# Block products that run on across the down tiles, four plain tiles, and a norm root on five columns

## What was changed

Four plain tiles in place of three, and passes of 5, 4, 4, 4 and 5 tiles. The block products run on across a pass's end: the first tile of the next pass makes A11, S2 and A12 with the older tile's A22 and S4 among them, then the eight down tiles of the pass before run, then come its S3 and S1 and the products of the next tile. The feed-forward norm's sums of squares are taken per token into five columns of 128 tokens, root and reciprocal are taken on these, and two matmuls with a diagonal matrix spread them to all partitions in PSUM, where VectorE reads them. The normed rows' differences go from GpSimd to VectorE with double buffers; h_hi of the residual goes from VectorE to ScalarE; and the first two tiles of layer 1 run one after the other. The diff, cut to its core:

```diff
-FF_PASSES = [5, 5, 4, 4, 4]
-FF_LEAD = 3
+FF_PASSES = [5, 4, 4, 4, 5]
+FF_LEAD = 4
...
+def turn_of(i):
+
+    for p in range(1, len(FF_PASSES)):
+        if i == pass_pairs(p)[0]:
+            return p - 1
+    return None
+
...
+            def next_high(n, c):
+                act.activation(h_hi[:, c, :], xT[:, c, :], ACT.Copy, scale=g_norm[:, n, c:c + 1]).then_inc(s_hhi, 1)
...
+            def lead_root(l):
+
+                act.wait_ge(s_warm, l * 4 + 3)
+                act.activation(warm[:, :], eps[:, :], ACT.Sqrt).then_inc(s_warm, 1)
+                act.wait_ge(stat_done, l * 4 + 4)
+                sqt.fire(act.activation(rstd5[:, :], psU[:, 1, 0:T // P], ACT.Sqrt, bias=eps[:, 0:1], scale=1.0 / D_MODEL))
+                act.wait_ge(s_lead_spread, l + 1)
+                act.activation(two(rstd[:, :]), psS[:, :, 0:HALF], ACT.Copy).then_inc(s_lead_copied, 1)
+                high(l, UNIT_FF + 2)
...
+            def cycle(l, i):
+
+                turn, last = turn_of(i), i == PAIRS - 1
+                if i > 0:
+                    p1_copy(l, i)
+                    part_high(l, i, S1)
+                    part_high(l, i, A22)
+                if turn is not None:
+                    high(l, UNIT_DOWN + KD * turn, cols=FF_PASSES[turn] * P)
+                elif not last:
+                    part_high(l, i + 1, A11)
+                if i > 0:
+                    part_high(l, i, S4)
+                    silu_second(l, i - 1)
+                    act_high(l, i - 1)
+                silu_first(l, i)
+                if turn is not None:
+                    for c in range(1, KD):
+                        high(l, UNIT_DOWN + KD * turn + c, cols=FF_PASSES[turn] * P)
+                    part_high(l, i + 1, A11)
+                if not last:
+                    part_high(l, i + 1, S2)
+                    part_high(l, i + 1, A12)
+                    part_high(l, i + 1, S3)
+                else:
+                    for c in range(2):
+                        high(l, UNIT_DOWN + KD * (len(FF_PASSES) - 1) + c, cols=FF_PASSES[-1] * P)
+                    silu_second(l, i)
+                    act_high(l, i)
...
                     tile_free(m)
                     passes(tile_ + s, s, [(k, hi[:, k, :], lo[:, k, :]) for k in range(n_k)], True, last_wait)
 
+            def token_sums(src, first, last_, start, stop):
+
+                for j in range(first, last_):
+                    out = pe.matmul(psU[:, 1, j:j + 1], src[:, j * P:(j + 1) * P], ones[:, 0:1], start=start and j == first,
+                                    stop=stop, skip_group_check=True)
+                return out
+
             def first_pair(l, unit, tile_, h_seen, sums):
 
 
...
                     unit_ready(l * UNITS + (unit + s))
                     tile_free(l * TILES + (tile_ + s))
                     for k in range(KD):
-                        if s == 0 and k == KD - 2:
+                        if s == 0 and k == KD - 3:
                             pe.wait_ge(s_xsum, sums)
-                            reduce_sum(sum_x, psS)
+                            token_sums(sum_x, 0, T // P, True, True).then_inc(stat_done, 1)
+                        if s == 0 and k == KD - 1:
+                            pe.wait_ge(s_lead_diag, l + 1)
+                            for half in range(2):
+                                last = pe.matmul(psS[:, half, 0:HALF], ones[:, :], lead_diag[:, half * HALF:(half + 1) * HALF],
+                                                 start=True, stop=True)
+                            last.then_inc(s_lead_spread, 1)
                         if s == 0:
                             pe.wait_ge(s_h, h_seen + (k + 1))
                         for w, x, s0, s1 in ((w_hi, h_hi, k == 0, False), (w_hi, h_lo, False, False), (w_lo, h_hi, False, k == KD - 1)):
...
 
             def lead_pair(l, h_seen):
 
-                for k in range(KD + LEAD):
+                lag = LEAD if l == 0 else KD
+                for k in range(KD + lag):
                     if k < KD:
                         lead_block(l, 0, k, h_seen)
-                    if k >= LEAD:
-                        lead_block(l, 1, k - LEAD, h_seen)
+                    if k >= lag:
+                        lead_block(l, 1, k - lag, h_seen)
 
...
+            def down(l, p):
+
+                unit, tile_ = UNIT_DOWN + KD * p, TILE_DOWN + KD * p
+                seen = l * (D_FF // P) + sum(FF_PASSES[:p + 1])
+                wait_alone(pe, s_act, seen - 1)
+                whole = p < len(FF_PASSES) - 1 or l < DEPTH - 1
+                with pe.Fori(0, KD // 2 - (0 if whole else 1)) as i:
+                    pair(l, i, unit, tile_, act_hi, act_lo, FF_PASSES[p], (s_act, seen))
+                if not whole:
+                    last_tiles(l, unit + KD - 2, tile_ + KD - 2, FF_PASSES[p])
+
...
-                if o == A11 and now >= 1:
-
-                    pe.wait_ge(s_silu_a, now - 1 if i and bank_set(i - 1) != y else now)
-                    if now >= 2 or i == 0 or bank_set(i - 1) == y:
-                        pe.wait_ge(s_last_two, now - 1 if i and bank_set(i - 1) != y else now)
+                if o == A11 and i == 0:
+
+                    pe.wait_ge(s_evac, l * TILES + (CREDIT + TILE_DOWN - 1))
+                    if now:
+                        pe.wait_ge(s_silu_a, now)
+                        pe.wait_ge(s_last_two, now)
+                elif o == A11 and now >= 2:
+                    pe.wait_ge(s_silu_a, now - 1)
+                    pe.wait_ge(s_last_two, now - 1)
+                    if y == 0:
+                        pe.wait_ge(s_evac, l * TILES + (CREDIT + TILE_DOWN + KD * sum(1 for j in range(i) if turn_of(j) is not None)))
+                elif o == S1 and i == 0:
+                    pe.wait_ge(s_evac, l * TILES + (CREDIT + TILE_DOWN))
...
-                for p, n in enumerate(FF_PASSES):
-                    pairs = pass_pairs(p)
-                    unit, tile_ = UNIT_DOWN + KD * p, TILE_DOWN + KD * p
-                    for i in pairs:
-                        if i < pairs[0] + 2:
-
-                            pe.wait_ge(s_evac, l * TILES + (CREDIT + tile_ - (1 if i == pairs[0] else 0)))
-                        product(l, i, A11)
-                        if i > pairs[0]:
-                            product(l, i - 1, A22)
-                        product(l, i, S2)
-                        if i > pairs[0]:
-                            product(l, i - 1, S4)
-                        product(l, i, A12)
-                        product(l, i, S3)
-                        if i == pairs[0]:
-                            pe.wait_ge(s_evac, l * TILES + (CREDIT + tile_))
-                        product(l, i, S1)
-                    product(l, pairs[-1], A22)
-                    product(l, pairs[-1], S4)
-                    if len(pairs) > 1:
-                        pe.wait_ge(s_last_two, l * PAIRS + pairs[-1])
-                    seen = l * (D_FF // P) + sum(FF_PASSES[:p + 1])
-                    wait_alone(pe, s_act, seen - 1)
-                    whole = p < len(FF_PASSES) - 1 or l < DEPTH - 1
-                    with pe.Fori(0, KD // 2 - (0 if whole else 1)) as i:
-                        pair(l, i, unit, tile_, act_hi, act_lo, n, (s_act, seen))
-                    if not whole:
-                        last_tiles(l, unit + KD - 2, tile_ + KD - 2, n)
-
...
+                for i in range(PAIRS):
+                    product(l, i, A11)
+                    if i > 0:
+                        product(l, i - 1, A22)
+                    product(l, i, S2)
+                    if i > 0:
+                        product(l, i - 1, S4)
+                    product(l, i, A12)
+                    if turn_of(i) is not None:
+                        pe.wait_ge(s_silu_a, l * PAIRS + i)
+                        pe.wait_ge(s_last_two, l * PAIRS + i)
+                        down(l, turn_of(i))
+                    product(l, i, S3)
+                    product(l, i, S1)
+                product(l, PAIRS - 1, A22)
+                product(l, PAIRS - 1, S4)
+                down(l, len(FF_PASSES) - 1)
...
+            def mix_rows(l, k):
+
+                n, src, dst = (l * KH + k) * 3, rows[k % 2], mixed[k % 2]
+                dve.wait_ge(s_norm, (l * KH + k) * 2 + 2)
+                if k >= 2:
+                    dve.wait_ge(s_nlo, nlo_count(l, k - 2, 4))
+                dve.tensor_tensor(dst[:, :, :].rearrange("p (a b) t -> p b a t", b=2)[:, 0],
+                                  src[:, :, :].rearrange("p (a b) t -> p b a t", b=2)[:, 1], src[:, 0:2, :], ALU.subtract).then_inc(s_mixed, 1)
+                dve.wait_ge(s_mixed, n + 1)
+                dve.tensor_tensor(dst[:, 1, :], src[:, 3, :], dst[:, 0, :], ALU.subtract).then_inc(s_mixed, 1)
+                dve.wait_ge(s_mixed, n + 2)
+                dve.tensor_tensor(dst[:, 3, :], src[:, 2, :], dst[:, 1, :], ALU.subtract).then_inc(s_mixed, 1)
+
...
+            def lead_root(l):
+
```

(207 more changed lines are left out.)

205 lines of the change are left out of this document (61 added, 144 removed).

## What the kernel has to compute

```python
def rmsnorm(x, g):
    x32 = x.astype(jnp.float32)
    y = x32 * lax.rsqrt(jnp.mean(x32 * x32, axis=-1, keepdims=True) + EPS)
    return (y * g.astype(jnp.float32)).astype(x.dtype)
...
        mixed = jax.nn.sigmoid(ga) * oa + jax.nn.sigmoid(gb) * ob
        x = x + mixed @ w_out[l]
        h = rmsnorm(x, g_ffn[l])
        x = x + (jax.nn.silu(h @ w_gate[l]) * (h @ w_up[l])) @ w_down[l]
```

## Where the time went without the edit

| what | before |
|---|---|
| time, median of 3 runs | 1886.18 us (1882.91 to 1887.8) |
| profiled execution, its own time | 1885.44 us |
| span of that execution | 1883.7 us |
| granted TensorE clock, mean | 0.987 |
| busy: PE / PEld | 1782.7 us (95%) / 1703.1 us (90%) |
| busy: DVE / ACT / POOL | 1106.5 us (59%) / 689.1 us (37%) / 534.1 us (28%) |

### Profiler output for the unedited kernel

The page is one execution under the profiler, slowest core; times in us unless marked ns, Lnnn a source line. Parts: engine busy times, 40 slices in busy tenths (PEclk is TensorE's granted clock), DMA queues, the critical chain, the costliest instruction groups (busy, mean ns, idle before and its releaser), DMA issues.

```text
span 1883.7 us, 31342 instructions
## 1 busy us (share of the span) xinstructions
PE 1782.7 (95%) x12078; PEld 1703.1 (90%) x12078; DVE 1106.5 (59%) x1686; ACT 689.1 (37%) x1389; POOL 534.1 (28%) x301
## 2 busy tenths in 40 slices
PE   6999999999899999999889999999997999999997
PEld 6898887999889999999889888779997999999997
DVE  4564455476674746556736543545766757556565
ACT  4244345412332423334321543453123334233344
POOL 1322321233442422323023223112335322323130
PEclk9999999999999999999999999999999999999999
DMA  5223522442113131222221235134421222212212
GB/s 186 86 72 113 143 73 84 136 162 78 47 64 114 48 109 58 100 68 68 68 79 68 78 118 129 55 117 142 141 71 56 80 88 74 95 62 73 91 55 90
DMA packets 63787, 171.24 MB, mean 91 GB/s; under 512 B 8120, under 2 KB 13912, under 8 KB 63512
## 3 DMA queue, kind: packets, MB, share of 16 engines
q1 hardware_dynamic: 62808, 167.73, 27.3%
q10 hardware_dynamic: 864, 1.97, 0.3%
HBM read 151.03 MB, written 19.43 MB: 90 GB/s over the span
## 4 chain that ended last, share of the span: by engine, by line
PE 79%; DVE 7%; ACT 4%; issue 3%; POOL 3%; DMA 2%; SPq 1%; POOLq 0%; DVEq 0%; ACTq 0%
PE acc L1460 31%; PE acc L1319 11%; PE acc L1497 11%; PE psU L1497 9%; PE psS L1497 4%; PE psU L1270 1%; PE psU L1284 1%; PE acc L1249 1%; POOL w_lo L685 1%; DMA w_raw<-in_w 1%; PE acc L1409 1%; PE psU L1299 1%; DVE s_lo L1919 1%; DVE a_lo L1919 1%; ACT pT L927 1%
## 5 line engine op out<-in xcount | busy, mean ns | idle before, releaser
L685 POOL TENSOR_TENSOR w_lo<-w_raw,w_hi 128x1024 fp32r<-128x1024 f32 x102 | 249.6, 2447 | 752.4 <-ACT w_hi L753 752.4
L753 ACT ACTIVATE w_hi<-w_raw 128x1024 fp32r<-128x1024 f32 (+2 forms) x190 | 169.8, 894 | 446.3 <-PE acc L1460 399.0
L722 POOL TENSOR_TENSOR s_raw<-w_raw 128x512 f32<-128x512 f32 x76 | 111.5, 1467 | 475.0 <-DMA w_raw<-in_w_pairs 355.2
L1460 PE MATMUL acc<-act_hi,w_hi 128*128 128x320 f32 x696 | 160.7, 312 | 16.4 <-DVE act_lo L1968 11.8
L1460 PE MATMUL acc<-act_hi,w_lo 128*128 128x320 f32 x696 | 158.6, 309 | 0.0
L1460 PE MATMUL acc<-act_lo,w_hi 128*128 128x320 f32 x696 | 158.6, 309 | 0.0
L2221 DVE TENSOR_TENSOR xT<-acc,xT 128x640 f32<-128x640 f32 x88 | 72.4, 823 | 141.8 <-PE acc L1460 141.7
L1319 PE MATMUL acc<-h_hi,w_hi 128*128 128x320 f32 x512 | 137.2, 349 | 1.2 <-DVE gate L1893 1.2
L1919 DVE TENSOR_TENSOR s_lo<-s_raw,s_hi 128x512 fp32r<-128x512 f32 x152 | 113.0, 758 | 41.6 <-ACT s_hi L773 41.4
L1460 PEld LDWEIGHTS acc<-act_hi,w_hi 128*128 128x128 f32 x696 | 115.6, 188 | 21.5 <-DVE act_lo L1968 14.5
L1460 PE MATMUL acc<-h_hi,w_hi 128*128 128x320 f32 x448 | 109.6, 327 | 25.9 <-POOL w_lo L690 11.0
(11 more groups left out here) (336 smaller groups left out, 4745.3 us busy)
## 6 DMA issues: line engine op xcount, KB each, us to landing
w_raw<-in_w SPq DMA_DIRECT2D x112, 512.0 KB, 3.5
w_raw<-in_w_pairs SPq DMA_DIRECT2D x76, 512.0 KB, 3.8
w_raw<-in_w SPq DMA_DIRECT2D x48, 256.0 KB, 2.6
gates<-gate SPq DMA_DIRECT2D x32, 320.0 KB, 2.2
tmp<-gates SPq DMA_DIRECT2D x32, 320.0 KB, 3.2
w_raw<-in_w SPq DMA_DIRECT2D x32, 320.0 KB, 2.8
cb_t<-in_cb_t SPq DMA_DIRECT2D x16, 256.0 KB, 3.1
cb_v<-in_cb_v SPq DMA_DIRECT2D x16, 256.0 KB, 2.8
```

What stands on the lines that cost most here:

```text
L685: pool.tensor_tensor(w_lo[:, s, :], w_raw[:, s, :], w_hi[:, s, :], ALU.subtract).then_inc(s_w_lo, 1)
L722: pool.tensor_tensor(part_raw[o][:, :], x, y, op).then_inc(s_sum, 1)
L753: act.activation(w_hi[:, slot, 0:cols], w_raw[:, slot, 0:cols], ACT.Copy).then_inc(s_w_hi, 1)
L1460: last = pe.matmul(acc[:, m % 2, half, 0:HALF], w, x[:, half * HALF:(half + 1) * HALF], start=s0, stop=s1)
```

## Expected

TensorE was taken to bound the kernel, with gains where it stands idle or runs at half clock. Sum: 1886 - 29 (lead stages) - 3 (pass ends) - 4 (layer 1's start) + 4 (added matmuls) = 1854 us, range 1841 to 1868.

## On the chip

Run time went down by 1.8%.

The changed kernel takes 1852.45 us, the median of 4 runs (1849.45 to 1854.47), against 1886.22 us before: a ratio of 0.9822, with a 95% interval from 0.9803 to 0.9841. Forecast were 1854 us, 1841 to 1868.

What follows compares the result with a forecast made beforehand.

Steps and rivals of the forecast that it cites:

- The lead stage: Plain tiles of both layers' feed-forward parts: some 36 us lost to idle TensorE and slow clock, 29 us expected back.
- The five-column root: Feed-forward norm: 4.17 us reciprocal of 128x640 shrinks to five columns, for a diagonal product and two matmuls, 1 us each.
- GpSimd's differences: Lead stage: differences move to VectorE, so GpSimd's weight subtractions no longer queue behind them; 11.0 us waited in four places.
- The fourth plain tile: Four plain tiles, about 56 us, give VectorE's 33 us before the first block operand room; added matmuls cost 3.6 us.
- The ends of the passes: Ends of passes: one more product covers TensorE's 11.8 us act_lo wait, w_lo 1.3 us late at eight turns; 3 us net.
- Layer 1's start: First two tiles in sequence, second one's weights wanted later: of 4.5 us idle and 3.3 us clock, 4 us back.

## Looking back

### Why the prediction was right in the sum, and where its steps failed

**The main cause.** The kernel is 33.8 us faster (1886.22 to 1852.45 us), and most of this comes from the lead stage of each feed-forward part, the plain tiles during which the operands of the block products are made: TensorE waits there far less for the other engines. The preparation of the operands (norm on five columns, row differences on VectorE, h_hi on ScalarE, layer 1's first tiles in sequence), put alone into the kernel before, gave 1864.09 us, and the fourth plain tile on top of it, with its passes of 5, 4, 4, 4 and 5 tiles, 1846.33 us. The block products' run-on across the down tiles, which gives the change its name, took 6.1 us back. What h_hi's move to ScalarE is worth by itself was not tried.

**The lead stage: right in kind, too large.** The prediction gave 36 us as lost there in both layers and 29 of them as coming back. From the first plain matmul to the first down tile the kernel before took 87.49 and 87.11 us for 456 matmuls, the changed one 82.14 and 82.19 us for 504 (up to its wait ahead of that tile). At 31.95/216 = 0.148 us for one, 39.7 us were lost before and 15.2 after: 24.5 us came back. By the same count 24.3 us are lost with the preparation alone and 11.4 with four plain tiles and no run-on. The prediction left the rest to a wait for the first block operands; TensorE shows no such wait in the changed kernel.

**The five-column root: judged as a delay, where it was work.** The prediction put a reciprocal of 4.17 us against a diagonal product and two matmuls, and before the runs I took the root for a small part, since the rows would start only some 2 us earlier. With the root on 128x640 alone put back the kernel took 1860.74 us, 8.3 us more. From the first normed row on VectorE works almost without a pause (36.7 of 39.1 us in layer 0 of the changed kernel, 45 operations that the prediction had put at 33 us), so each us that an instruction takes counts, in both layers: with the old root it was busy for 51.2 us in layer 0's plain tiles in place of 46.0. TensorE then waited 4.9 us for VectorE's half_p, where it had not waited, 6.9 in place of 4.3 us for GpSimd's weight subtractions, and 3.3 in place of 2.3 us for a_lo: 8.5 us more. Not all of this is the reciprocal: the old root also brings back a factor read from SBUF, told at the end.

**GpSimd's differences: right that they cost, wrong in the path.** The prediction had GpSimd's weight subtractions queue behind its row differences. With the differences alone put back on GpSimd the kernel took 1862.74 us, and TensorE's waits for the subtractions rose from 4.3 to 12.4 us. But GpSimd was idle just before the late ones: in each layer of the kernel before for 11.2 and 6.1 us, until ScalarE's w_hi was there. One of them, in GpSimd's timeline:

```profile
514.21 2.40 POOL L690 TENSOR_TENSOR w_lo<-w_raw,w_hi 128x1024 fp32r<-128x1024 f32 x1 [6.06 <-ACT w_hi L753]
```

In ScalarE's list that w_hi stands behind the hi parts of the normed rows or of their differences, so late rows and late differences delay the weights by way of ScalarE.

**The fourth plain tile: right in kind, its worth not sized.** The prediction named the room that it gives VectorE, and 3.6 us of added matmuls. With three plain tiles and the preparation TensorE stood for 6.0 us in each layer until the first block operand was there; with four it did not, and the kernel went from 1864.09 to 1846.33 us. Not all of these 17.8 us are the tile's: in the traces 5.4 of them lie in layer 1 before its feed-forward part (461.6 to 456.3 us), most of it in a wait of 3.6 us whose cause is open, as told at the end.

**The ends of the passes: wrong.** Expected was a gain of 3 us net, because one more product would cover the chain to act_lo while w_lo came about 1.3 us late at each of eight turns (a turn is the end of a pass that another follows). The step did not hold in its own numbers: 11.8 - 8 x 1.3 is 1.4 us, and 3.1 of the 11.8 us were waited in the last pass of each layer, which has no product after it. The w_lo came late as expected: TensorE waits 1.32 or 1.45 us for it at each turn, 10.8 us in eight. TensorE and VectorE at the turn at 646 us of the changed kernel, in two timelines:

```profile
648.48 0.57 PE L1494 MATMUL acc<-act_hi,w_hi 128*128 128x320 f32 x2 [1.32 <-DVE w_lo L1943]
```

```profile
645.53 0.82 DVE L1987 TENSOR_TENSOR four<-acc,half_p 128x640 f32<-128x640 f32 x1 [1.31 <-PE acc L1550]
646.27 0.68 DVE L1953 TENSOR_TENSOR s_lo<-s_raw,s_hi 128x512 fp32r<-128x512 f32 x1
646.99 0.82 DVE L1996 TENSOR_TENSOR four<-four 128x640 f32<-128x640 f32 x1
647.74 0.68 DVE L1943 TENSOR_TENSOR w_lo<-w_raw,w_hi 128x512 fp32r<-128x512 f32 x1
```

The down tile needs w_lo, and VectorE makes it last of the four. With that one instruction moved ahead of them the kernel took 1846.2 us. Two prices were missed. In the last pass of each layer the wait for act_lo grew from 1.53 to 2.26 us, where the kernel without the run-on waits 0.66: both w_lo now stand before the last sums in VectorE's list, and in each layer VectorE stands 3.3 us before the second, until ScalarE has made its w_hi. And the second block tile follows the first at once, while its weights come in only when the plain tiles have left their place, so TensorE waits 2.3 us for its a_lo (1.3 in the kernel before). With the run-on alone undone, waits for act_lo and VectorE's w_lo are 14.0 us in sum, against 15.3 and those 2.3 in the changed kernel. That is 3.6 of the 6.1 us; in the traces 5.3 lie in the two feed-forward parts, so some of it is not accounted for.

**Layer 1's start: right.** Its first two tiles alternated by blocks before, so the second one's weights were wanted early; for running them one after the other 4 us were expected. With the alternation alone put back the kernel took 1856.57 us, 4.1 more, with a wait of 4.0 us for these weights.

So the forecast missed the time by 1.6 us, and that is luck, for its terms missed by more. It had 4.5 us too much in the lead stage, and 3 us of gain at the passes, where the waits for act_lo and VectorE's w_lo grew from 13.2 to 15.3 us. Against these stand gains that it did not count. One is the last pass of layer 0: the kernel before waits there another 3.2 us for VectorE's w_lo between down tiles, and with h_hi moved to ScalarE and w_lo ahead of the squares that is 0.3 us in the kernel with preparation alone and nothing in the changed one. Another is a wait of 2.9 us in layer 1 of the kernel before with 3.4 us of half clock right behind it (some 1.7 us), at which no part of the change aimed.

### What to carry to other kernels

When an engine in order is busy nearly all through a stage, ask of each instruction how long it holds that engine, not only when its result comes; moving work off it, shortening it, or giving the stage more time are worth more than its place in the chain suggests. Before a long chain is hidden behind one more product, list everything the next consumer needs, since the wait passes to the first thing left late: here a weight half that had nothing to do with the chain. And undo each part of a change alone: this one's largest rewrite was the part that lost time, and one that was taken for a small part was worth 8.3 us.

### What the runs showed of the hardware

A VectorE instruction with two inputs in SBUF can stretch to over three times its length when it starts while GpSimd works. In the kernel before, the second normed row of each pair took 1953 ns in the mean: four of the eight took 3.00 to 3.04 us, each started beside a GpSimd subtraction (the longest beside one from 499.89 to 502.92 us), the others 0.88. The first rows, none of which started beside one, took 885 ns in the mean:

```profile
L1977 DVE SCALAR_TENSOR_TENSOR norm_b<-xT,g_norm,rstd 128x640 f32<-128x640 f32 x8 | 15.6, 1953 | 0.0
...
L1977 DVE SCALAR_TENSOR_TENSOR norm_a<-xT,g_norm,rstd 128x640 f32<-128x640 f32 x8 | 7.1, 885 | 0.3
```

With the factor read from PSUM all sixteen rows take 877 ns in the mean, and so do the two in each layer that lie beside a GpSimd subtraction from end to end; the kernel with the root undone, which reads the factor from SBUF, has 1292, with four rows of 1.98 to 3.09 us. Where VectorE is already at work it is GpSimd that stretches: in that kernel a GpSimd subtraction from 496.23 us took 4.72 us in place of 2.41, while three such VectorE instructions beside it took their usual 0.82. The Trainium skill, page "SBUF — State Buffer", section "Who interferes with whom", says that a VectorE instruction with two SBUF inputs contends with a GpSimd instruction that reads SBUF, and that one with at most one SBUF input, outside the 2-port perf modes, does not; the traces agree. The prediction had not counted on it, and it reaches TensorE: in the kernel before each of the four stretched rows stands just ahead of a half_p in VectorE's list, and these are the four for which TensorE waited 7.7 us. With the root undone both waits for half_p, 4.9 us, follow a scaling that reads its factor from SBUF and took 3.0 us beside GpSimd, where the changed kernel's took 0.81. How much of the 8.3 us is this and how much the reciprocal was not tried apart: over two layers they are 20.0 - 13.4 = 6.6 us of rows and 8.3 us of reciprocal, less 0.4 and some 1.7 for what replaced it.

The same wait of 1.74 us for w_lo between plain tiles left the granted clock at 1.00 in layer 0 and was followed by half clock in layer 1 (0.97 over that stage). In the kernel with the first down tile's w_lo moved, the same two waits left it at 1.00 in both layers.

In the two kernels with three plain tiles a weight load in layer 1 landed late, 9.5 and 10.2 us after its issue where the changed kernel's took 3.8, beside a copy to and from memory that reorders the query rows. That copy's median was 8.7 us before, 5.9 us in the changed kernel, and TensorE waited 2.9 us before, 3.6 with the preparation alone, for what depended on the weights. The changed kernel's DMA issues in that stretch:

```profile
w_raw<-in_w SPq DMA_DIRECT2D x5, 512.0 KB, 4.7
...
qB<-turned SPq DMA_DIRECT2D x2, 320.0 KB, 5.9
kB<-kpeT SPq DMA_DIRECT2D x1, 512.0 KB, 7.8
```

The same in the kernel before:

```profile
w_raw<-in_w SPq DMA_DIRECT2D x4, 512.0 KB, 7.1
...
qB<-turned SPq DMA_DIRECT2D x2, 320.0 KB, 8.7
kB<-kpeT SPq DMA_DIRECT2D x1, 512.0 KB, 11.3
```

The six kernels with four plain tiles lack that wait, or have 0.2 us of it (with the row differences on GpSimd, where that load took 6.9 us). The program is the same there; whether the place of the data in memory or the moment decides was not tried and stays open.
